# TensorE multiplies operands at hand in six of its waits, and the gate rows of a delta projection are split around the first convolution

### What does this kernel compute?

```python
def half_ffn(h, shift, scale, gate, g_pre, g_post, w13, w2):
    u = modulate(rmsnorm(h, g_pre), shift, scale)
    return h + 0.5 * gate * rmsnorm(swiglu(u, w13, w2), g_post)
...
    qkv = jax.nn.silu(causal_depthwise_conv(qkv, conv_w)).astype(f32)
    q, k, v = jnp.split(qkv, 3, axis=-1)
    q = l2_normalize(to_heads(q)) * (DN_HEAD_DIM ** -0.5)
    k = l2_normalize(to_heads(k))
    v = to_heads(v)
    beta = jax.nn.sigmoid(b.astype(f32))
    g = -jnp.exp(a_log.astype(f32)) * jax.nn.softplus(a.astype(f32) + dt_bias.astype(f32))
    o = gated_delta_rule(q, k, v, g, beta)
...
    g_cum = jnp.cumsum(g, axis=-1)
```

### Which lines change?

A helper `keep_running` issues matmuls of operands that are in SBUF already, 128 x 128 x 512, into a bank whose contents are overwritten later. It is called in the joined norms (40 matmuls in the first, 34 in the second), in the strip norm (6 and 14, and 2 ahead of each part of `gates2` but the first), at the end of the first projection (9), and in the delta projection ahead of the early scores (13) and the last turn (10). In the rows of the delta projection the wait for the selection table moves behind the operations that don't use it; the scans and what follows them move behind the first taps (`dve_sums`); the exponentials move behind slot 1, and the small matmuls, which stood together behind slot 2, are split into three groups in the middle of slots 3, 4 and 5.

```diff
--- before.py
+++ after.py
@@ -207,6 +207,12 @@
     e.nc.tensor.matmul(out, wh, xh, start=first, stop=False)
     e.nc.tensor.matmul(out, wh, xl, start=False, stop=False)
     return e.nc.tensor.matmul(out, wl, xh, start=False, stop=last)
+
+
+def keep_running(e, bank, w, x, n):
+
+    for _ in range(n):
+        e.nc.tensor.matmul(bank[:, :], w, x, start=True, stop=True)
 
 
 def pe_feature_major(e, p, kt, ntile, xh, xl, ctx, between=None, ready=None, half=None, weights=None):
@@ -940,6 +946,7 @@
         self.e, self.st, self.sums, self.w, self.y, self.x = e, Stage(e, name), sums, sums.w, sums.y, sums.x
         self.uh, self.ul, self.pre, self.g, self.store, self.joint = uh, ul, pre, g, store, joint
         self.r1, self.r2, self.third = r1, r2, third
+        self.idle = (4, 6, 12, 18) if joint else (7, 5, 8, 14)
         w, sb, q = self.w, self.st.sb, self.w // NSTRIP
         self.R2, self.R1 = sb("r2s", [P, w], TMP), sb("r1s", [P, w], TMP + W * 4)
         self.sd1, self.inv1, self.a, self.b, self.c, self.d, self.sd2, self.inv2 = (
@@ -977,12 +984,19 @@
         if self.joint:
             pe.wait_ge(self.sums.pick_in, 16)
             pe.wait_ge(self.e.acc_free, self.g)
+        pe.wait_ge(self.e.w_split, self.g + 1)
+        w = self.e.whi[self.g % 2]
+        w, x, n = w[:, 0:P], w[:, 0:512], self.idle
+        keep_running(self.e, self.r1[0], w, x, n[0])
         pe.wait_ge(self.inv1_ready, 1)
         self.spread(self.r1, self.inv1, self.r1_psum)
+        keep_running(self.e, self.r2[0], w, x, n[1])
         pe.wait_ge(self.inv2_ready, 1)
         self.spread(self.r2, self.inv2, self.r2_psum)
         pe.wait_ge(self.r1_ready, 1)
+        keep_running(self.e, self.r1[0], w, x, n[2])
         pe.wait_ge(self.r2_ready, 1)
+        keep_running(self.e, self.r1[0], w, x, n[3])
 
     def unpack(self, act, dst, bank, ready, done):
 
@@ -1149,15 +1163,19 @@
 
     def __init__(self, e, name, sums, y, uh, ul, seg, post, store):
         super().__init__(e, name, T, y, uh, ul, seg, post=post, store=store)
-        self.sums, self.res_after = sums, None
+        self.sums, self.res_after, self.g = sums, None, START[seg][0]
         self.sd, self.inv = (self.st.sb(n, [P, P], TMP + (3 + m) * W * 4 - m * W * 2) for m, n in enumerate(("sd", "inv")))
 
     def pe(self, pe):
+        w = self.e.whi[self.g % 2]
+        pe.wait_ge(self.e.w_split, self.g + 1)
+        keep_running(self.e, self.r(0, 0), w[:, 0:P], w[:, 0:512], 6)
         pe.wait_ge(self.rstd_ready, 1)
         for j in range(NSTRIP):
             last = self.e.nc.tensor.matmul(strips(self.r(0, 0))[:, :, 64 * j:64 * j + 64],
                                            self.sums.pick[:, j * P:(j + 1) * P], self.inv[:, :], start=True, stop=True)
         last.then_inc(self.mean_ready, 1)
+        keep_running(self.e, self.e.bank[self.sums.bank], w[:, 0:P], w[:, 0:512], 14)
 
     def act_root(self, act):
         e = self.e
@@ -1525,6 +1543,8 @@
             slots(pe, x0, x0 + 1, tm(False))
             rows.pe(pe)
             slots(pe, x0 + 1, x1, tm(False))
+            pe.wait_ge(e.acc_free, b - 1)
+            keep_running(e, e.bank[2 * (b % 2)], uh[:, 0, 0:P], uh[:, 0, 0:T], 9)
 
         @block.scalar
         def _(act):
@@ -2434,7 +2454,6 @@
         nc, e, R, x, t1, t2, H = self.e.nc, self.e, self.R, self.x, self.t1, self.t2, DNH
         db, al = PARAM_AT["dt_bias"], PARAM_AT["a_log"]
 
-        act.wait_ge(self.sel_in, 16)
         nc.scalar.activation(x[:, :], self.GR[0:H, :], ACT.Identity, bias=e.params[0:H, db:db + 1]
                              ).then_inc(self.x_ready, 1)
         act.wait_ge(self.x_ready, 1)
@@ -2444,6 +2463,7 @@
         nc.scalar.activation(self.ea[:, :], e.params[0:H, al:al + 1], ACT.Exp)
         act.wait_ge(self.exp_ready, 1)
         nc.scalar.activation(t1[:, :], t2[:, :], ACT.Ln, bias=e.one_col[0:H, 0:1]).then_inc(self.ln_ready, 1)
+        act.wait_ge(self.sel_in, 16)
         nc.scalar.activation(R[:, 1, :], self.GR[32:32 + H, :], ACT.Sigmoid).then_inc(self.beta_ready, 1)
 
     def act_decays(self, act):
@@ -2463,12 +2483,15 @@
             ins.then_inc(self.chain, 1)
             dve.wait_ge(self.chain, done[0])
 
-        dve.wait_ge(self.sel_in, 16)
         link(nc.vector.memset(zero[:, :], 0.0))
         dve.wait_ge(self.ln_ready, 1)
 
         link(nc.vector.scalar_tensor_tensor(x[:, :], x[:, :], 0.0, t1[:, :], ALU.max, ALU.add))
         link(nc.vector.tensor_scalar(x[:, :], x[:, :], self.ea[:, 0:1], -1.0, ALU.mult, ALU.mult))
+
+    def dve_sums(self, dve):
+        nc, R, x, zero = self.e.nc, self.R, self.x, self.zero
+        dve.wait_ge(self.sel_in, 16)
         for c in range(NCH):
             cc = slice(c * P, (c + 1) * P)
             last = nc.vector.tensor_tensor_scan(R[:, 0, cc], zero[:, cc], x[:, cc], 0.0, ALU.add, ALU.add)
@@ -2480,14 +2503,17 @@
                                            ALU.subtract, ALU.mult)
         last.then_inc(self.kd_pre, 1)
 
-    def pe_columns(self, pe):
+    def pe_ends(self, pe):
         e, H = self.e, DNH
         pe.wait_ge(self.rows_ready, 1)
-        pe.wait_ge(self.beta_ready, 1)
         for h in range(H):
             e.nc.tensor.matmul(e.bank[5][:, h * NCH:(h + 1) * NCH], self.SEL[:, h * P:(h + 1) * P],
                                self.R[:, 0, P - 1::P], start=True, stop=True)
-        for c in range(NCH):
+
+    def pe_columns(self, pe, half):
+        e, H = self.e, DNH
+        pe.wait_ge(self.beta_ready, 1)
+        for c in range(NCH // 2 * half, NCH // 2 * (half + 1)):
             for r in range(4):
                 at = (c * 4 + r) * H
                 last = e.nc.tensor.matmul(e.bank[4][:, at:at + H], self.R[:, r, c * P:(c + 1) * P], e.ident[0:H, 0:H],
@@ -2495,12 +2521,12 @@
         last.then_inc(self.col_psum, 1)
 
     def act_ends(self, act):
-        act.wait_ge(self.col_psum, 1)
+        act.wait_ge(self.col_psum, 2)
         self.e.nc.scalar.activation(self.GL[:, :, :], self.e.bank[5][:, 0:DNH * NCH].rearrange("p (h c) -> p h c", c=NCH),
                                     ACT.Exp).then_inc(self.gl_ready, 1)
 
     def dve_columns(self, dve):
-        dve.wait_ge(self.col_psum, 1)
+        dve.wait_ge(self.col_psum, 2)
         self.e.nc.vector.tensor_copy(self.COL[:, :, :, :].rearrange("p c r h -> p (c r h)"),
                                      self.e.bank[4][:, 0:NCH * 4 * DNH]).then_inc(self.col_ready, 1)
 
@@ -2704,6 +2730,9 @@
             def turn_slot(i):
 
                 for n in range(2):
+                    if i == NS - 1 and n == 0:
+                        pe.wait_ge(e.acc_free, g0 + NS - 1)
+                        keep_running(e, e.bank[2 * ((g0 + NS - 2) % 2)], xh[:, 0, 0:P], xh[:, 0, :], 10)
                     if n == 0:
                         pe.wait_ge(silu_done, i + 1)
                     else:
@@ -2718,7 +2747,13 @@
                                                    target(i, n)[:, c * P:(c + 1) * P], e.ident[:, :])
                     last.then_inc(turned, 1)
 
-            slots(pe, *START["gates2"], fm(1, ready=lambda k: pe.wait_ge(front.lo_ready, k + 1)))
+            def ready(k):
+
+                if k:
+                    keep_running(e, e.bank[6], e.whi[a % 2][:, 0:P], xh[:, 0, :], 2)
+                pe.wait_ge(front.lo_ready, k + 1)
+
+            slots(pe, *START["gates2"], fm(1, ready=ready))
             def prep(c, x):
                 kk, qk, bc = prep_banks(c, x)
                 cc = slice(c * P, (c + 1) * P)
@@ -2767,6 +2802,8 @@
                 last.then_inc(s["prep"], 1)
 
             def early_scores(x):
+                if x == 0:
+                    keep_running(e, e.bank[2 * ((g0 + NS - 2) % 2) + 1], xh[:, 0, 0:P], xh[:, 0, :], 13)
                 wait(pe, "dec", x + 1)
                 for n in range(4):
                     h = 4 * x + n
@@ -2887,13 +2924,13 @@
                 if hi == 2 * KT:
                     last.then_inc(e.slot_done, 1)
 
+            small = {3: lambda: rows.pe_ends(pe), 4: lambda: rows.pe_columns(pe, 0), 5: lambda: rows.pe_columns(pe, 1)}
             for i in range(NS):
-                slots(pe, g0 + i, g0 + i + 1, fm(2, between=(lambda: early_scores(i - NS + 2)) if i >= NS - 2 else None,
+                slots(pe, g0 + i, g0 + i + 1, fm(2, between=(lambda: early_scores(i - NS + 2)) if i >= NS - 2 else
+                                                small.get(i),
                                                 half=half_done if i == NS - 1 else None))
                 if i:
                     turn_slot(i - 1)
-                if i == 2:
-                    rows.pe_columns(pe)
                 if i == NS - 3:
                     early_keys(0)
                 if i == NS - 2:
@@ -3031,9 +3068,9 @@
                 if 1 <= i <= NQK:
                     square(i - 1)
                 finish(i)
-                if i == 0:
+                if i == 1:
                     rows.act_decays(act)
-                if i == 3:
```

(5 more changed lines are left out.)

### What does the profiler show before the change?

The page is one execution under the profiler, slowest core; times in us unless marked ns, Lnnn a source line. Parts: engine busy times, 40 slices in busy tenths (PEclk is TensorE's granted clock), DMA queues, the critical chain, the costliest instruction groups (busy, mean ns, idle before and its releaser), DMA issues. The chain is left out here.

```text
span 2642.2 us, 37407 instructions
## 1 busy us (share of the span) xinstructions
PE 2501.9 (95%) x15022; PEld 2137.2 (81%) x15022; DVE 1423.6 (54%) x2011; ACT 751.4 (28%) x1205; POOL 1295.7 (49%) x417
## 2 busy tenths in 40 slices
PE   7999999998999999998999998998999999959997
PEld 5888888887898788876888886777988888948775
DVE  5687787377764652026111215357644063369997
ACT  5101000134211421105110113435532011137874
POOL 1465465442652057673778776464446776600000
PEclk9999999999998999998999998899999999979998
DMA  7243443224211022232222224120112322639994
GB/s 279 99 144 135 148 155 127 101 70 156 80 64 51 1 100 96 80 134 78 93 82 103 95 88 189 64 80 18 55 44 96 129 90 86 235 129 388 376 378 161
DMA packets 57030, 335.47 MB, mean 127 GB/s; under 512 B 7124, under 2 KB 8276, under 8 KB 27648
## 3 DMA queue, kind: packets, MB, share of 16 engines
q1 hardware_dynamic: 55312, 327.84, 33.8%
q0 software_dynamic: 1584, 5.78, 0.5%
HBM read 315.23 MB, written 22.07 MB: 128 GB/s over the span
## 5 line engine op out<-in xcount | busy, mean ns | idle before, releaser
L189 POOL TENSOR_TENSOR whi<-raw,one_col 128x2048 fp32r<-128x2048 f32 (+4 forms) x155 | 519.6, 3352 | 793.8 <-PE bank L209 661.1
L192 POOL TENSOR_TENSOR wlo<-raw,whi 128x2048 fp32r<-128x2048 f32 (+4 forms) x155 | 682.8, 4405 | 12.2
L358 DVE SCALAR_TENSOR_TENSOR cond_junk<-cond_ring,cond_rows 128x1024 f32<-128x1024 f32 x112 | 237.6, 2121 | 16.5 <-DMA cond_ring<-w_ada_rows_dram 8.4
L207 PE MATMUL bank<-uh_a,whi 128*128 128x512 f32 (+1 forms) x704 | 237.4, 337 | 1.8 <-POOL wlo L192 1.3
L208 PE MATMUL bank<-ul_a,whi 128*128 128x512 f32 (+1 forms) x704 | 237.1, 337 | 0.0
L209 PE MATMUL bank<-uh_a,wlo 128*128 128x512 f32 (+1 forms) x704 | 236.8, 336 | 0.0
L4054 DVE TENSOR_TENSOR moe_wl<-moe_raw,moe_wh 128x2048 fp32r<-128x2048 f32 x84 | 189.4, 2282 | 7.2 <-DMA xs_scratch<-moe_tok,moe_dest 5.4
L3990 ACT ACTIVATE moe_wh<-moe_raw 128x2048 fp32r<-128x2048 f32 x84 | 159.8, 1912 | 25.3 <-PE bank L3965 19.3
L207 PEld LDWEIGHTS bank<-uh_a,whi 128*128 128x128 f32 x704 | 133.9, 190 | 16.9 <-issue 2.9
L207 PE MATMUL bank<-uh_b,whi 128*128 128x512 f32 x352 | 138.9, 395 | 7.9 <-DVE ul_b L1073 6.9
L209 PEld LDWEIGHTS bank<-uh_a,wlo 128*128 128x128 f32 x704 | 133.7, 190 | 14.1
(11 more groups left out here) (641 smaller groups left out, 6389.6 us busy)
## 6 DMA issues: line engine op xcount, KB each, us to landing
moe_raw<-moe_w_dram SPq DMA_DIRECT2D x84, 1024.0 KB, 7.4
cond_ring<-w_ada_rows_dram SPq DMA_DIRECT2D x56, 512.0 KB, 3.6
raw<-gu_a_dram SPq DMA_DIRECT2D x22, 1024.0 KB, 5.8
raw<-gu_b_dram SPq DMA_DIRECT2D x22, 1024.0 KB, 4.8
raw<-wqkv_dram SPq DMA_DIRECT2D x12, 1024.0 KB, 4.8
raw<-dn_b_dram SPq DMA_DIRECT2D x16, 704.0 KB, 4.0
n_ada<-w_ada_dram SPq DMA_DIRECT2D x8, 1024.0 KB, 19.8
raw<-wv_dram SPq DMA_DIRECT2D x8, 1024.0 KB, 4.8
```

The source lines that it names most:

```text
L189: e.nc.gpsimd.tensor_tensor(e.whi[p][:, 0:f], e.raw[p][:, 0:f], e.one_col[:, 0:1].to_broadcast([P, f]), ALU.mult).then_inc(e.w_hi, 1)
L192: e.nc.gpsimd.tensor_tensor(e.wlo[p][:, 0:f], e.raw[p][:, 0:f], e.whi[p][:, 0:f].bitcast(F32), ALU.subtract).then_inc(e.w_split, 1)
L207: e.nc.tensor.matmul(out, wh, xh, start=first, stop=False)
L358: V.scalar_tensor_tensor(self.junk[:, :], w[:, :], 1.0, self.rows[:, s, :], ALU.mult, ALU.mult, accum_out=e.mods[:, n0 + u, s:s + 1]).then ...
```

### How long did it take before?

| | |
|---|---|
| time, median of 3 runs | 2645.53 us (2642.16 to 2646.66) |
| profiled execution | 2644.04 us, span 2642.2 us |
| TensorE matmul busy | 2501.9 us (95%) |
| VectorE / ScalarE / GpSimd busy | 1423.6 / 751.4 / 1295.7 us |
| granted TensorE clock, mean | 0.974 of full |

### Faster or slower?

Change in run time: -0.61%.

The changed kernel took 2629.51 us (median of 5 runs, 2622.89 to 2634.44) against 2645.53 us before (2642.16 to 2647.94). The ratio is 0.9939, with a 95% interval of 0.9925 to 0.9954: faster by 16 us, 12 to 20. The profiled execution took 2629.51 us with a span of 2627.6 us, 14.6 us less than the span before. Its executions differ among themselves by 11.5 us, and the fastest had the highest mean clock (0.986 at 2622.89 us, 0.982 at 2634.44 us).

The account below looks back on a forecast made before the run. TensorE, busy 95% of the span, was taken to set the end, so time returns only where it waits or runs at half clock. 2.8 + 1 + 1 + 1.6 + 0.7 + 9.9 + 3.8 = 20.8 us gave 2626 us, range 2619 to 2634.

Parts of the forecast that it names:

- 9 for the wait: First turn of the delta projection: TensorE's waits of 6.70 and 1.11 us for the taps vanish, 9 us.
- 0.9 for the clock behind it: Behind the first turn's wait: TensorE no longer resumes at half clock, 0.9 us.
- 3.8 for the small matmuls: Small column matmuls, one 7.7 us stretch: split over three slots they should not drop the clock, 3.8 us back.
- the 5.6 us of scans and differences: Gate rows on VectorE, 1645.5 to 1651.1: moved behind the taps, which then begin near 1640 and end near 1645.
- First joined norm: Before the first projection: fills through the 7.73 us wait keep the clock from half, saving about 2.8 us.
- the second joined norm: At this norm the products wait on VectorE until 1252.6 either way, so the gain is 0.
- Its fill of 18 matmuls and 4.1 us: First joined norm: 18 matmuls of 0.23 us, 4.1 us in all, fit the 7.73 us wait.
- Strip norm: At the strip norm only the last products are freed, about 1 us.
- early scores: Before the early scores: 13 fills (3.0 us) fit the 3.73 us wait, about 1.6 us saved.
- last turn: At the last turn of the delta projection: a saving of about 0.7 us.
- Start of the mLSTM scan: At the start of the scan: a saving of about 1 us.

### Why was the prediction right in direction and size, and where its steps missed?

The forecast was 2626 us, from a sum of 20.8 us of gains; measured were 2629.5 us and a gain of 16 us (12 to 20). The same kernel, run again in a second set, took 2623.0 us and gained 23.0.

**Main cause: the gate rows.** Before the change VectorE finished the row operations of the delta projection at 1651.1 us and only then began the first convolution taps, so TensorE waited 6.70 and 1.11 us for the first SiLU results, which it transposes (the first turn), and went on at half clock. With the row work rearranged the taps begin at 1636.6, and the wait is gone. With the row work changed and every fill left out, the kernel took 2632.6 us against 2645.9 us, 13.3 us less, and its trace gained 14.2 us between the last product of the feed-forward layer and the end of slot 5 of the delta projection (counted from 0). In that set the changed kernel gained 23.0 us, so the gate rows carry more than half of the gain and the fills the rest. The forecast had 13.7 us for the rows: 9 for the wait, 0.9 for the clock behind it, 3.8 for the small matmuls. The 9 holds the two waits, 7.8 us, and also the turn's own matmuls at half clock, which the forecast didn't say: from the end of the slot to the end of the turn were 10.0 us before and 1.03 after. Measured without the fills, 10.2 us were gained up to the small matmuls and 4.0 from there on, so both terms were right. But not all of the second is owed to the split. With the small matmuls put back in one stretch the changed kernel's trace loses 2.4 to 2.5 us there, and about 1.6 are gained even so: the clock was at half for 6.83 us then, against 10.24 in the kernel before.

**Why the rows took so long.** The forecast took the 5.6 us of scans and differences of the rows as their own cost and said that moving them frees so much, with the taps beginning near 1640; they began at 1636.6. Most of the row work's time was waiting. Row operations that take 0.47 us and 0.86 us elsewhere took 4.71 us and 4.24 us, and ended within 0.3 us of the end of an instruction of GpSimd, which splits the next weight tile into a high and a low part there. The late selection table, a transfer that ScalarE waited for ahead of its first row operation (landed near 1631.9, ScalarE idle 5.63 us for it) had pushed them into that split. The Trainium skill, page "SBUF — State Buffer", section "SBUF: two separate sides", states that VectorE and GpSimd share a pair of ports as an exclusive lock for a whole instruction, the later one blocking fully, when VectorE's operation runs in a 2-port mode, or has two SBUF inputs while GpSimd's reads SBUF. The traces agree: the taps, which read one operand from PSUM, take 4.52 us for six beside the split and 4.54 us with GpSimd idle, and row operations with two SBUF inputs are held (3.31 us for the first). In which mode the held operations with one input ran, the traces don't show. With only the scans and differences put back ahead of the taps, four differences took 8.56 us, through both instructions of a split, and 2.7 of 15 us were lost; with only the wait for the table put back, 3.4 of 15 us. So either half of the edit takes away most of the wait, and both are needed for the rest. The forecast of the wait came out although its account of the rows was wrong in this step: it was enough that the taps' results were there when the slot ended.

**First joined norm: 2.8 us forecast, 1.2 measured.** The step "half clock lasts from 608.99 to about 614.9, so holding the clock up saves about 2.8 us" is mis-sized. The fills did hold the clock at full (1.00 in the window where it was 0.50), and the lead reached 2.6 us, but then TensorE ran into the producer, and 1.4 us were given back: VectorE delivers one part of the operand each 3.5 us (four operations, 0.87 us apart), and at full clock TensorE needs about 3.15 us for a part's matmuls. Before, TensorE began at half clock, fell behind, and so found its operands waiting. The forecast checked the second joined norm for this (0 forecast, 0 measured) and not the first. Its fill of 18 matmuls and 4.1 us was also too small: the last wait holds 30, which take 7.11 us and still fit.

**Strip norm, early scores, last turn.** Forecast 1, 1.6 and 0.7 us. With the fills alone the strip norm gained 0.67 us, and scores and turn together 2.4 us. Right, the first a little high. Added up, the places on which the traces agree gain 18.6 us: 1.2, 15.0 for the strip norm and the rows, and 2.4.

**Start of the mLSTM scan: 1 us forecast, none shown.** Against the one trace of the kernel before, six traces with fills there gain between -0.5 and 2.6 us on the stretch around the scan, and the one further trace without them loses 6.3. The two traces of the same changed kernel differ by 1.5 us there, which is more than the forecast effect, and it stays open.

**What the sum left out.** The first trace of the changed kernel loses 4.8 us in the chunk loop of the delta rule, where the clock was at half for about 14 us. The same program run again lost nothing there, after the same instructions with the same busy time. So it is not a cost that the change always has. Four of the six traces with fills lose 1.6 to 4.8 us in this loop and the further trace without fills 0.15, and whether the fills make such a loss more likely wasn't shown. The kernel's times scatter by 14 us over nine runs (2620.6 to 2634.4), those of the kernel before by 12 us (2638.7 to 2651.1). The Trainium skill, page "TensorE: Matmul & The Clock Gate", section "What's actually happening", says that the watch on TensorE's activity runs free and doesn't restart with a kernel. That agrees with two executions of one program in which the clock fell in one and not in the other.

**What stays open.** The kernel before with the fills alone took 2636.6 us, 9.4 us less (5.6 to 12.2), and the changed kernel with the fills left out took 9.7 us more than with them in the same set (2632.6 against 2623.0). The places where the traces agree add up to 4.3 us. So in that set the fills brought more than the forecast had for them (7.1 us), but not where it said. Part of the rest may lie in the mLSTM scan: there the clock was at half for 10 to 17 us in the six traces with fills, and for 17 and 27 us in the two without. Two traces can't show it.

### What carries over to other kernels?

When a short operation of VectorE lasts several microseconds, look at what GpSimd ran beside it and whether both ended together; then moving the operation, or what makes it late, by a few microseconds can bring more than the operation itself costs. Before keeping the clock up through a wait, compare the producer's pace with the consumer's at full clock: at the first joined norm 2.6 us were gained and 1.4 of them given back when the consumer had caught up. Small matmuls that must be done are better put one group at a time between dense ones (2.4 to 2.5 us here).

### What did the runs show of the hardware?

- The granted clock can fall while TensorE is busy all the time. In two groups of small matmuls, together 6.6 us long (8 partitions, 4 to 8 columns), it went from 1.00 to a mean of 0.78 and then 0.54 in 5 us windows with 5.00 us of busy time each. Groups of 1.95 us inside dense slots left it at 1.00.
- Fills of dense matmuls held it at full through waits of 7.7 us, 5.1 us, 4.2 us and 3.7 us, in each of six traces.
- Row operations of VectorE on 8 partitions lasted until the end of GpSimd's instruction beside them: 0.47 us became 4.71, and four together went from 0.86 to 8.56 us, of which two were held, for 3.61 and 4.62 us. The profile shows this as a longer operation, with no wait ahead of it.
